# z projected inside the backward scan, x transposed in place, dt's chain inside the projection

## The edit

- The z items leave the projection. Each of the first 16 steps of the backward scan now computes one token tile of z (512 and 256 channels, one PSUM bank each) on PE, and ACT applies SiLU to it. The weights of z are loaded during the projection into places that have come free.
- hx and x are kept as [tile][channel block][128]. x is transposed tile by tile in place, one tile per item late in the projection; ACT alone copies it back.
- dt is computed token-major from hx directly (18 tiles times 8 products of 24 columns) at item 15, in place of chunk 22; its chain follows at items 16 to 24, ahead of the Fourier fold. The store of the decays to DRAM comes right after it.
- The Fourier products move behind items of chunks 11 to 14, two steps per item.
- The four chunks of C skip the context group.
- The set of convolutions on DVE is token group 2 of every late chunk and group 4 of chunks 14 to 20 (before: of the odd chunks).
- The late `w_ada` loads are queued three chunks later relative to the `w_in` loads: slice q goes behind `w_in` load q+10 (before: q+7). Their products stay at the same chunks.
- Both barriers over SP are gone; each engine waits itself for the last modulation, the last x tile and the last activation of the projection.
- The buffers are laid out anew; the second pair of FFN weights is loaded after the last output product (before: after product 10).

```diff
-        hxT = M.alloc([8, T], BF16)
+        hxT = M.alloc([16, 8, 128], BF16)
+        off_hcT = M.top
         hcT = M.alloc([8, CT], BF16)
         off_xbcX = M.top
-        xbcX = M.alloc([6, T], BF16)
+        xbcX = M.alloc([16, 6, 128], BF16)
         off_uT = M.top
         uT = M.alloc([2, T], BF16)
         off_zcm = M.top
...
-        chunks = [8, 9, 10, 0, 1] + list(range(11, 23))
+        chunks = [8, 9, 10, 0, 1] + list(range(11, 22))
         pos = {c: n for n, c in enumerate(chunks)}
         items = [(c, g) for g in range(5) for c in chunks[:3]]
         items += [(c, g) for c in (0, 1) for g in range(1, 5)]
-        items += [(h, i) for i in range(16) for h in (2, 3)]
-        items += [(c, g) for c in chunks[5:] for g in range(5)]
-        z_cols = {2: slice(0, 512), 3: slice(512, 768)}
+        items += [(c, g) for c in chunks[5:] for g in range(5) if c < 18 or g > 0]
...
-        by_dve = [n for n in conv_items if n >= 15 and (items[n][1] == 2 or (items[n][1] == 4 and items[n][0] % 2 == 1))]
+        by_dve = [n for n in conv_items if n >= 15 and (items[n][1] == 2 or (items[n][1] == 4 and 14 <= items[n][0] < 21))]
         by_pe = [n for n in conv_items if n not in by_dve]
-
...
-        late = {n: c - 14 for n, (c, g) in enumerate(items) if c >= 14 and c < 22 and g == 4}
-        dft_at = items.index((2, 0)) + 3
+        conv_outs = [[m for m in (n - 1, n - 4) if m >= 15 and m in (by_pe if m == n - 1 else by_dve)] for n in range(len(items) + 4)]
+        last_out = items[[m for outs_ in conv_outs for m in outs_][-1]]
+
+        late = {n: c - 14 for n, (c, g) in enumerate(items) if c >= 14 and g == 4}
+        atok_at = items.index((11, 3))
...
+        def proj_over(eng):
+
+            eng.wait_ge(*modv.at(11))
+            eng.wait_ge(*xtok_a.at(NCH - 1))
+            eng.wait_ge(*pevac_a.at(*last_out))
...
+        def pool_ada_late(pool, q):
+            t = q + 4
+            if q == 0:
+                pool.wait_ge(*dft_ps.at(7))
+            if q >= 2:
+                pool.wait_ge(*ada.at(t - 2))
+            pool.dma_start(out=wa2[q % 2], in_=wada_v[:, :, t * 512:(t + 1) * 512]).then_inc(*wa2_ld[q % 2].landed(t))
...
-            pool.wait_ge(*ada.at(3))
-            pool.dma_start(out=wz, in_=win_v[:, :, 256:1024]).then_inc(*wz_ld.landed())
-            for p in range(3, 17):
+            for p in range(3, 16):
                 pool_win(pool, p)
-                if 7 <= p < 15:
-                    q = p - 7
-                    t = q + 4
-                    if q == 0:
-                        pool.wait_ge(*dft_ps.at("mid"))
-                    if q >= 2:
-                        pool.wait_ge(*ada.at(t - 2))
-                    pool.dma_start(out=wa2[q % 2], in_=wada_v[:, :, t * 512:(t + 1) * 512]).then_inc(*wa2_ld[q % 2].landed(t))
+                if p == 7:
+                    pool.wait_ge(*fold.at("odd"))
+                    pool.dma_start(out=wz_lo, in_=win_v[:, :, 256:768]).then_inc(*wz_ld.landed("lo"))
+                    pool.dma_start(out=wz_hi, in_=win_v[:, :, 768:1024]).then_inc(*wz_ld.landed("hi"))
+                if p >= 10:
+                    pool_ada_late(pool, p - 10)
+            pool_ada_late(pool, 6)
+            pool_ada_late(pool, 7)
...
         def sp_program(sp):
             sp_x(sp)
             sp_dft(sp)
+            sp.wait_ge(*hlT_a.at(1, 1))
+            sp_decay_store(sp)
             sp_rows(sp)
-            sp.wait_ge(*modv.at(11))
-            sp.wait_ge(*pevac_a.at(22, 4))
-            sp.wait_ge(*tap.at(by_dve[-1], 6))
-            sp.wait_ge(*padded.at(21, 4))
-            sp_over(sp, "proj")
+            proj_over(sp)
             sp_decay_const(sp)
-            sp.wait_ge(*xtok_a.at(16))
-            sp.wait_ge(*xtok_v.at(17))
-            sp.wait_ge(*hlT_a.at(1))
-            sp.wait_ge(*hlT_v.at(1))
-            sp.wait_ge(*dts_a.at("wstt"))
-            sp_decay_store(sp)
-            sp_over(sp, "dt")
             sp_decay(sp)
...
-            if c in z_cols:
-                pe.wait_ge(*wz_ld.at())
-                pe.wait_ge(*proj_out(n - 2))
-                width = z_cols[c].stop - z_cols[c].start
-                for k in range(8):
-                    ins = pe.matmul(PB(pa)[:, 0:width], lhsT=hxT[:, k, gidx * 128:(gidx + 1) * 128], rhs=wz[:, k, z_cols[c]],
-                                    start=(k == 0), stop=(k == 7))
-                ins.then_inc(*proj.inc(c, gidx))
...
-                if dft_at <= n < dft_at + 8:
-                    pe_atok(pe, n - dft_at)
-                elif dft_at + 8 <= n < dft_at + 16:
-                    pe_dft(pe, n - dft_at - 8)
-                elif n == dft_at + 16:
+                if n == 15:
+                    pe_dt_raw(pe)
+                elif n == 18:
+                    pe_dt_sums(pe)
+                elif n == 23:
+                    pe_hlT(pe, 0, hlA, (7, 4))
+                    pe_hlT(pe, 1, hlU, (5, 6))
+                if atok_at <= n < atok_at + 8:
+                    pe_atok(pe, n - atok_at)
+                elif n == dft_mid_at:
                     pe_dft_mid(pe)
+                elif n in dft_step:
+                    for i in dft_step[n]:
+                        pe_dft(pe, i)
+                if n in xtok_at:
...
-                pe.wait_ge(*(xtok_a if bank == 6 else xtok_v).at(cc - 2))
+                pe.wait_ge(*xtok_a.at(cc - 2))
+            else:
+                pe.wait_ge(*yf_v.at("all"))
+            pe.wait_ge(*pevac_a.at(13, 0 if cc < 2 else (cc + 2) // 4))
             for j in range(6):
-                srcx = xbcc[:, j, cc * 128:(cc + 1) * 128] if cc < 2 else xbcX[:, j, (cc - 2) * 128:(cc - 1) * 128]
-                ins = pe.transpose(out=PBH(bank)[:, j * 128:(j + 1) * 128], in_=srcx, identity=ident)
...
-        def pe_dt(pe):
+        def pe_dt_raw(pe):
+            pe.wait_ge(*wdt_ld.at())
+            pe.wait_ge(*hx_a.at(4, 5))
+            pe.wait_ge(*hx_v.at(4, 7))
             for cc in range(NCH):
-                ins = pe.matmul(PB(0)[:, cc * 24:(cc + 1) * 24], lhsT=dtr[0:24, cc * 128:(cc + 1) * 128], rhs=ident32[0:24, 0:24],
-                                start=True, stop=True)
+                for k in range(8):
+                    h = hcT[:, k, cc * 128:(cc + 1) * 128] if cc < 2 else hxT[:, cc - 2, k, :]
+                    ins = pe.matmul(PB(4)[:, cc * 24:(cc + 1) * 24], lhsT=h, rhs=wdt[:, k, :], start=(k == 0), stop=(k == 7))
             ins.then_inc(*dts_ps.inc("raw"))
-            for cc in range(7):
-                pe_xtok(pe, cc)
+
+        def pe_dt_sums(pe):
             pe.wait_ge(*dts_v.at("dA"))
-            cum = PB(1)[:, 0:NCH * 24].rearrange("p (c h) -> p c h", c=NCH)
...
-            for cc in range(7, 12):
-                pe_xtok(pe, cc)
-            pe_hlT(pe, 0, hlA, (3, 4))
-            pe_hlT(pe, 1, hlU, (5, 0))
-            for cc in range(12, NCH):
-                pe_xtok(pe, cc)
+            pe.matmul(PB(6)[:, 0:NCH * 24], lhsT=ones32, rhs=flat(dA), start=True, stop=True).then_inc(*dts_ps.inc("cum"))
+
+        def pe_z(pe, i):
+
+            for half, (bank, w, n) in enumerate(((SC[0], wz_lo, 512), (SC[1], wz_hi, 256))):
+                pe.wait_ge(*wz_ld.at("hi"))
+                if i < 15:
+                    pe.wait_ge(*zev.at(i + 1, half))
+                for k in range(8):
+                    ins = pe.matmul(PB(bank)[:, 0:n], lhsT=hxT[:, i, k, :], rhs=w[:, k, :], start=(k == 0), stop=(k == 7))
+                ins.then_inc(*zmm.inc(i, half))
 
         def pe_btok(pe, n):
 
...
+                if n < 16:
+                    pe_z(pe, 15 - n)
+            pe.wait_ge(*zev.at(0, 1))
...
         def pe_program(pe):
             pe_proj(pe)
-            pe.wait_ge(*stage.at("proj"))
-            pe_dt(pe)
-            pe.wait_ge(*stage.at("dt"))
+            proj_over(pe)
             pe_scan(pe)
             pe_mix(pe)
             pe_ffn(pe)
...
+                if n == 15:
+                    act_dt(act)
+                elif n == 20:
+                    act_dt_exp(act)
+                elif n == 24:
+                    act_hlT(act)
+                if n - 1 in xtok_at:
+                    act_xtok(act, xtok_at[n - 1])
                 if n in (2, 5):
                     t0, nt = groups[n // 3 + 3]
                     for i in range(t0, t0 + nt):
                         act_square(act, i)
...
+        def act_z(act, i):
+            for half, bank in enumerate(SC):
+                act.wait_ge(*zmm.at(i, half))
+                part = slice(512 * half, 512 + 256 * half)
+                act.activation(out=z_tok[:, i, part], in_=PB(bank)[:, 0:part.stop - part.start], func=AF.Silu).then_inc(*zev.inc(i, half))
...
+                if n < 16:
+                    act_z(act, 15 - n)
             act_hin(act, 2)
...
+                    if n == 16:
+                        dve_dt_raw(dve)
+                    elif n == 18:
+                        dve_dA(dve)
+                    elif n == 20:
```

(147 more changed lines are left out.)

198 lines of the change are left out of this document (81 added, 117 removed).

## The computation

```python
def mixer_inputs(h, w_in, conv_w, conv_b, rows, row_len, full):
    p = h @ (w_in if full else w_in[:, XBC_OFF:])
    ...
    xbc = jax.nn.silu(conv_rows(rest[..., :CONV_DIM], conv_w, conv_b, rows, row_len))
    dt_raw = rest[..., CONV_DIM:]
    xs = xbc[..., :SSD_WIDTH]
    Bm = xbc[..., SSD_WIDTH:SSD_WIDTH + BC_WIDTH]
    Cm = xbc[..., SSD_WIDTH + BC_WIDTH:]

def reference(...):
    ...
        # context: only the final states of both directions are used
        y_c, hf_c, hb_c = ssd_bidir(xs_c, B_c, C_c, dt_c, ..., h0, h0, keep_ctx)
        y_x, _, _ = ssd_bidir(xs_x, B_x, C_x, dt_x, ..., hf_c, hb_c, True)
        # mixer_output: y = rms_norm((y + xs * d_skip) * silu(z), g_ssd)
        x = x + gm_x * rms_norm(mixer_output(uf_x, z_x, xs_x, y_x, ...), g_post_mix[l])
        x = x + gf_x * rms_norm(swiglu(hx2, ...), g_post_ffn[l])
```

## Where the time went without the edit

| what | value |
|---|---|
| time, median of 3 runs | 1137.97 us (1130.44 to 1138.84) |
| time of the profiled execution | 1135.69 us |
| its span on the slowest core (core 4) | 1134.2 us |
| spans of the 8 cores | 1120.4 to 1134.2 us |
| PE busy | 967.0 us, 85% of the span |
| DVE busy | 500.7 us, 44% |
| ACT busy | 398.4 us, 35% |
| POOL busy | 324.6 us, 29% |
| chain that ended last, by engine | PE 62%, DMA 11%, DVE 10%, issue 7%, ACT 4%, POOL 3% |

### Profiler output for the unedited kernel

One profiled execution on the slowest core, in us unless ns is written; L12 is line 12 of the kernel. 1 busy time (PEld: TensorE's weight loads), 2 busy tenths in 40 slices (PEclk: granted clock), 3 DMA queues, 4 the chain that ended last, 5 costly groups with the idle time before them and its releaser, 6 DMA issues.

```text
span 1134.2 us, 18137 instructions; the slowest of 8 cores (1120.4 to 1134.2 us)
## 1 busy us (share of the span) xinstructions
PE 967.0 (85%) x5806; PEld 497.3 (44%) x5885; DVE 500.7 (44%) x856; ACT 398.4 (35%) x763; POOL 324.6 (29%) x424
## 2 busy tenths in 40 slices
PE   1288999997899546877778899999999999999997
PEld 1144455543444533555544444444443444444443
DVE  3343312774564387899977851121101252111034
ACT  2244123442344444687866651111101211111021
POOL 5111000000110076798855641112011311222101
PEclk9999999998999856999989999999998999999999
DMA  9938544535770100000426356665354796787312
GB/s 211 192 97 155 39 103 66 56 42 70 94 95 6 60 11 1 3 4 3 77 62 148 108 93 79 80 80 66 59 76 62 115 197 82 109 114 103 58 46 112
DMA packets 102354, 91.73 MB, mean 81 GB/s; under 512 B 21592, under 2 KB 91672, under 8 KB 102136
## 3 DMA queue, kind: packets, MB, share of 16 engines
q0 software_dynamic: 90240, 55.63, 38.2%
q1 hardware_dynamic: 12024, 34.93, 9.7%
HBM read 137.39 MB, written 8.78 MB: 129 GB/s over the span
## 4 chain that ended last, share of the span: by engine, by line
PE 62%; DMA 11%; DVE 10%; issue 7%; ACT 4%; POOL 3%; DVEq 1%; ACTq 0%; POOLq 0%; SPq 0%
PE ps L1137 13%; PE ps L1144 13%; PE ps L1183 10%; PE ps L800 8%; DMA arena<-w_in 6%; DMA arena<-w_ada 4%; PE ps L826 4%; PE ps L786 4%; PE ps L1199 3%; DVE arena L1663 2%; DVE arena L1670 2%; DVE arena L1758 1%; ACT arena L1346 1%; DVE arena L1700 1%; PE ps L877 1%
## 5 line engine op out<-in xcount | busy, mean ns | idle before, releaser
L1137 PE MATMUL ps<-arena 128*128 128x512 bf16 x690 | 164.9, 379 | 1.8 <-DVE arena L1793 1.1
L1144 PE MATMUL ps<-arena 128*128 128x512 bf16 x690 | 165.1, 379 | 0.7
L800 PE MATMUL ps<-arena 128*128 128x512 bf16 (+2 forms) x647 | 142.4, 368 | 20.1 <-DMA arena<-w_in 15.5
L1814 DVE TENSOR_TENSOR arena<-arena,ps 128x512 bf16<-128x512 bf16 x88 | 60.5, 688 | 222.9 <-PE ps L1144 222.9
L1446 ACT ACTIVATE arena<-ps 128x512 bf16<-128x512 f32 x88 | 52.6, 597 | 239.0 <-PE ps L1137 239.0
L1183 PE MATMUL ps<-arena 128*128 128x512 bf16 x517 | 118.2, 385 | 4.2 <-DVE arena L1830 2.5
L1137 PEld LDWEIGHTS ps<-arena 128*128 128x128 bf16 x704 | 68.6, 98 | 83.7 <-issue 1.5
L1144 PEld LDWEIGHTS ps<-arena 128*128 128x128 bf16 x704 | 68.9, 98 | 83.1
L800 PEld LDWEIGHTS ps<-arena 128*128 128x128 bf16 (+1 forms) x664 | 65.0, 100 | 87.6 <-issue 26.2
L1183 PEld LDWEIGHTS ps<-arena 128*128 128x128 bf16 x528 | 52.1, 99 | 70.1 <-issue 10.9
L1555 DVE SCALAR_TENSOR_TENSOR arena<-arena 128x512 f32<-128x512 bf16 x102 | 76.6, 751 | 11.0 <-DVE arena L1555 0.5
(11 more groups left out here) (190 smaller groups left out, 1462.5 us busy)
## 6 DMA issues: line engine op xcount, KB each, us to landing
arena<-x SPq DMA_DIRECT2D x32, 512.0 KB, 5.2
arena<-w_ada POOLq DMA_DIRECT2D x12, 1024.0 KB, 12.3
arena<-w_gate POOLq DMA_DIRECT2D x22, 512.0 KB, 7.3
arena<-w_up POOLq DMA_DIRECT2D x22, 512.0 KB, 9.1
arena<-w_down POOLq DMA_DIRECT2D x44, 256.0 KB, 5.3
out<-arena SPq DMA_DIRECT2D x16, 512.0 KB, 2.7
arena<-w_in POOLq DMA_DIRECT2D x16, 256.0 KB, 9.6
arena<-dftc SPq DMA_DIRECT2D x8, 256.0 KB, 5.1
```

Of the source, the lines that this page charges most:

```text
L800: ins = pe.matmul(PB(pa)[0:wc, 0:ntok], lhsT=w[:, k, 0:wc], rhs=rhs, start=(k == 0), stop=(k == 7))
L1137: ins = pe.matmul(PB(gb), lhsT=wgs[n % 2][:, k, fi * 128:(fi + 1) * 128], rhs=h2T[:, k, tok0:tok0 + 512], start=(k == 0), stop=(k == 7))
L1144: ins = pe.matmul(PB(ub), lhsT=wus[n % 2][:, k, fi * 128:(fi + 1) * 128], rhs=h2T[:, k, tok0:tok0 + 512], start=(k == 0), stop=(k == 7))
L1814: dve.tensor_tensor(out=hT[:, fc, tg * 512:(tg + 1) * 512], in0=sg[tg], in1=PB(1 if tg == 0 else 3), op=ALU.mult).then_inc(*hid.inc(hh, fc ...
```

## Expected

The prediction took PE to bound the projection, and short steps over all engines the dt stage; in the backward scan PE waits on DVE and POOL. 1138 - 97 + 41 = 1082 us, range 1064 to 1102 us.

## Timing with the edit

The edit saved 6.1% of the run time.

The changed kernel takes 1067.52 us (median of 4 runs, 1065.16 to 1069.42), against 1138.4 us before (median of 4). The ratio is 0.9391, with a 95% interval of 0.9344 to 0.9438: 6.1% faster, some 70 us. Some executions of these kernels show a lower granted clock on one die and take longer, so the ratios are of the others alone, and each is to the kernel before as timed beside it (1135.1 to 1144.9 us beside the experiments), so that a ratio and the difference of two times can disagree by some microseconds.

The account below looks back on a forecast made before the run.

Parts of the forecast that it names:

- the z products: In the projection: 44.5 us of PE work, on a PE that never waits there, goes away.
- A step of the scan with z: Backward scan: a step of 2.4 us becomes 3.5 us with z at full clock, and PE sets the pace.
- The term of 17 us: Backward scan: 16 steps that now hold z cost about 17 us more.
- The strongest way to end slower: Backward scan clock stays at 0.56, adding 64 us, not 17; eight w_ada waits cost 4 us each: 1155 us.
- The waits for w_in and w_ada: In the projection: most of PE's 15.5 us of w_in waits go; about 6 us of w_ada slice waits come.
- The dt stage: After the projection: 32 us go; about 13 us of PE work and 5 us of chain waits return in the projection.
- The context's C: In the projection: C's context products go, about 7 us by the mean of 365 ns for wider ones.

## Review

### Why the prediction was right in its result, and which terms were off

The forecast was 1082 us with a range of 1064 to 1102 us; measured were 1067.52 us against 1138.4. Direction and cause were as forecast, the gain was 14 us larger.

**The main cause** is that the z products, 44.5 us of PE time in a part of the projection where PE hardly stood still (busy 70.9 of 71.5 us), were put into the backward scan, where PE waited on DVE or POOL for 1.1 to 1.2 us in each step of 2.4 us. There they cost 11.8 us. With z computed in one block ahead of the backward scan, and all else as changed, the kernel took 1103.6 us. The forward scan, which follows the backward one, then began 34.5 us later on core 4 (the slowest in both profiles) and 36.2 us later on the mean of the eight cores: about half of what the whole change gained up to there (75.8 and 70.1 us). A higher clock would not have shortened the old scan by itself: with z ahead, PE's clock in the scan was 0.62 and its steps took 2.3 to 2.4 us, and early ones, still at full clock (four state products in 0.49 us), waited 1.0 to 1.4 us for POOL all the same. It counts together with z. By an estimate from these steps, 2.4 us with z's 2.60 us added would be 5.0 us; the step took 3.15 us, and of the 1.85 us saved about 1.15 us are the old waits, and 0.7 us are the step's other products, which took 1.25 us at a clock of 0.55 and 0.55 us at 0.97.

**A step of the scan with z, forecast as 3.5 us, took 3.15.** The term of 17 us was over-sized; it measured 11.8. The forecast took 2.8 us a tile, a busy time that includes the end of the last product, which overlaps the next one, and 0.7 us for the rest; the trace shows 2.60 and 0.55 us from start to start. The strongest way to end slower, a clock that stays at 0.56 in the scan, did not come: it was granted at 0.97, as PE had no waits left.

**The waits for w_in and w_ada, forecast as most of 15.5 us gone (13.5 us in the sum) and 6 us new,** net 7.5 us, were 15.5 us gone and 3.9 us new on core 4, net 11.6. The mechanism was as said: the w_in load stood behind POOL's wait for a w_ada product. The kernel before with only the late w_ada loads queued later was 17 us faster (12 to 23 by its interval), with no such wait left on PE of core 4, old or new. There the forward scan began 16.6 us earlier, and on the mean of the eight cores 10.6 us earlier, for PE of the others had waited for w_in only 4.3 to 11.2 us. The forecast was read from core 4 alone, and even so the term was under-sized.

**The dt stage, forecast as 32 us gone, 13 us of PE work and 5 us of waits new,** net 14 us. From the last product of the projection to the first product of the backward scan's state it took 35.4 us before and 5.6 after, so 29.8 us went. The projection took in 8.9 us of x transposes, 2.0 of sums, 2.0 of decay transposes, 3.8 us of dt products and a wait of 2.7 us, 19.4 us in all; but the old dt chunk, 8.0 us of PE, went too, which the sum had left out. Net 18.4 us. With the stage put back (dt still computed the new way) the kernel took 1083.28 us, 11 us more by the ratios, and the forward scan began 17.8 us later on core 4 and 16.2 us on the mean of the eight.

**The context's C, forecast as 7 us,** was 8.2 us, on core 4 and on the mean of the eight, with it put back; PE's groups of 256 columns grew by 8.6 us, so none of this work was hidden.

**What isn't split by a run:** of the 88.0 us up to the backward scan (282.6 to 194.6 us on core 4) the terms above make 44.5 + 15.5 - 3.9 + 18.4 + 7.8 = 82.3 us, with 7.8 us for C as 60 products of 0.13 us. These are busy times that overlap a little, so the sum is good to some microseconds only. The granted clock, 0.94 from 245 to 366 us before and 0.97 to 0.98 after, is a small part of the rest: with only the w_ada loads queued later it was 1.00 there, and PE's busy time fell by just 1.7 us. One more convolution went from PE to DVE; what it and the moved Fourier products are worth is not shown.

**Given back behind the scan:** on core 4 of the profiled execution 5.1 us were lost from the first FFN product (582.6 to 1019.9 us to the last pass, 437.3 us against 432.2 before). One w_up load took 16.3 us there, and PE waited 2.9 us for it:

```profile
839.69 16.28 DMA arena<-w_up
```

With z ahead, with the dt stage back and with C back this stretch took 432.4, 431.9 and 432.5 us on core 4, with the same FFN instructions and the same late load of the second weight pair. On the other cores of the changed kernel it took 432.0 to 434.3 us, and up to 436.1 us in the kernel before with only the w_ada loads queued later, which has the old order of the FFN loads. So the 5.1 us vary with core and execution, and no run shows them as a cost of the change.

### What to carry to other kernels

Look for two stages that follow each other where one has no PE idle time and the other waits in every step: work with loose deadlines moved from the first into the second costs only what exceeds the waits and what a higher clock takes off the work that was there (here 44.5 us became 11.8). A barrier stage is worth less than its length, as its work must be done somewhere (here a stage of 31 us was worth about 16). An engine that both waits and issues loads should issue the load with the nearest deadline first: loads with waits at the wrong place in POOL's stream were worth 17 us in time and 5 to 17 us on single cores, and it needed no new buffer.

### What the runs showed of the hardware

- 144 products of 24 columns, each with its own load of 128x128 weights, took 3.6 us on PE, 25 ns each. The chunk that they replace had the 24 output channels as weights and the tokens as columns: 32 products of 512 columns took 7.0 us and 8 of 256 columns 1.0 us. The Trainium skill, page "TensorE: Matmul & The Clock Gate", section "Wait — 56ns, not 53.3ns?", says that the time from one start to the next never gets below about 25 ns, however few the columns; this trace agrees:

```profile
120.57 3.75 PE L940 MATMUL ps<-arena 128*128 128x24 bf16 x144
124.17 5.34 PE L805 MATMUL ps<-arena 128*128 128x512 bf16 x24
```

- The same loads made PE wait differently on the eight cores: its waits for w_in ranged from 4.3 to 15.5 us before, and the core that waited longest was the slowest. The Trainium skill, page "HBM Reference", section "Specifications (TRN2)", says that the two NeuronCores of a domain share its bandwidth; no run here separates that from other causes.
- PE's granted clock was lower where PE waited in every step. The backward scan ran at 0.55 with 1.1 to 1.2 us of waiting in steps of 2.4 us, at 0.62 with z ahead, and at 0.97 with z inside and no wait, where the same four state products took 0.49 us (2.4 GHz) and not 0.80 us (1.2 GHz).
